# A gate's bias row added by six fp32r products in place of three fp32 products

### Which function is being tuned?

```python
h = rmsnorm(x, ln_pre)
y = fox_mixer(h, fox_w_in, fox_b_f, fox_w_out)    # attention with forget gates, times silu(z), @ w_out
x = x + rmsnorm(y, ln_post)
gate = sigmoid(x @ ple_w_gate + ple_b_gate)
x = x + (p @ ple_w_proj) * gate
```

### What was edited?

The bias row is split into two fp32r parts, as the other operands are: ScalarE copies it (and a row of ones) to fp32r in `p_split`, VectorE subtracts. Each of the three fp32 products becomes two fp32r products, of the ones with the high and with the low part. The two parts are kept in row 0 of the softmax buffer `lp`, which is declared twice at one address, as fp32 and as fp32r. TensorE waits for the low part in place of the load.

```diff
--- before.py
+++ after.py
@@ -254,7 +254,6 @@
         xqt = sb("xqt", [P, 2, KT, P], F32R)
         wraw = sb("wraw", [P, 3, D], F32)
         wsp = sb("wsp", [P, 2, 2, D], F32R)
-        lp = sb("lp", [P, 2, T], F32)
         cb = sb("cb", [P, 2, T], F32)
         mask_sb = sb("mask_sb", [P, T], F32)
         rstd_b = sb("rstd_b", [P, T], F32)
@@ -275,6 +274,15 @@
         nmax = sb("nmax", [P, HEADS], F32)
         rsum = sb("rsum", [P, HEADS], F32)
         rinv = sb("rinv", [P, HEADS], F32)
+
+
+        def shared(name, shape):
+            with nc.sbuf_tensor(name, shape, F32) as first:
+                pass
+            return first, sb(name + "_split", shape, F32R)
+
+        ones_r = sb("ones_r", [1, P], F32R)
+        lp, lp_w = shared("lp", [P, 2, T])
         ps = ctx.enter_context(nc.psum_tensor("ps", [P, 8, HALF], F32))
 
         def f32(ap):
@@ -303,6 +311,7 @@
         p_raw, p_sp = cb[:, 0, 0:PLE], kt_[:, 1, :, 0:PLE].rearrange("p s (k n) -> p s k n", k=PK)
         x1, yg, work = v[:, 2], v[:, 3], v[:, 4]
         xq_last, g_post_b, b_row = mask_sb, v[:, 5], cb[0:1, 1]
+        b_sp = (lp_w[0:1, 0], lp_w[0:1, 1])
 
         x_in = [sem(f"x_in{k}") for k in range(KT)]
         w_in = {r: sem(f"w_in_{r}") for r in raw_place}
@@ -328,6 +337,7 @@
             "pt_hi", "pt_lo"))
         (vs_hi, vs_lo, pv_done, folded, rinv_set, o_summed, oz_set, oz_turned, oz_hi, oz_lo) = map(sem, (
             "vs_hi", "vs_lo", "pv_done", "folded", "rinv_set", "o_summed", "oz_set", "oz_turned", "oz_hi", "oz_lo"))
+        (b_hi, b_lo) = map(sem, ("b_hi", "b_lo"))
         (y_ready, y_squared, y_scaled, ycol_dve, ycol_act, x1_set, x1_turned, x1_hi, x1_lo, ple_ready, g_ready, g_sig,
          g_mul, g_add) = map(sem, (
              "y_ready", "y_squared", "y_scaled", "ycol_dve", "ycol_act", "x1_set", "x1_turned", "x1_hi", "x1_lo",
@@ -637,10 +647,11 @@
                     turn(ps[:, OT, 3 * P:4 * P], oz[:], ident[:]).then_inc(oz_turned, 1)
                 elif what == "gate_bias":
                     n = a[0]
-                    pe.wait_ge(b_in, 16)
+                    pe.wait_ge(b_lo, 1)
                     pe.wait_ge(*((oz_set, HEADS), (pt_lo, HEADS - 1), (y_scaled, 1))[n])
                     part = FINISH[n]
-                    mm(ps[:, G_BANK[n], 0:part.stop - part.start], ones[0:1, :], b_row[:, part], start=True, stop=False)
+                    for h in range(2):
+                        mm(ps[:, G_BANK[n], 0:part.stop - part.start], ones_r[:], b_sp[h][:, part], start=(h == 0), stop=False)
                 elif what == "x1_turn":
                     n = a[0]
                     pe.wait_ge(x1_set, n + 1)
@@ -749,6 +760,10 @@
                     act.wait_ge(p_in, 16)
                     act.wait_ge(logits_ready, HEADS)
                     A(p_sp[:, 0].rearrange("p k n -> p (k n)"), p_raw, ACT.Copy).then_inc(p_hi, 1)
+                    act.wait_ge(b_in, 16)
+                    act.wait_ge(turned, HEADS)
+                    A(ones_r[:], ones[0:1], ACT.Copy).then_inc(b_hi, 1)
+                    A(b_sp[0], b_row, ACT.Copy).then_inc(b_hi, 1)
                 elif what == "k_drain":
                     pr, n = a
                     act.wait_ge(k_whole, 2 * pr + n + 1)
@@ -909,6 +924,8 @@
                     dve.wait_ge(p_hi, 1)
                     tt(p_sp[:, 1].rearrange("p k n -> p (k n)"), p_raw,
                        f32(p_sp[:, 0].rearrange("p k n -> p (k n)")), ALU.subtract).then_inc(p_lo, 1)
+                    dve.wait_ge(b_hi, 2)
+                    tt(b_sp[1], b_row, f32(b_sp[0]), ALU.subtract).then_inc(b_lo, 1)
                 elif what == "k_drain":
                     pr, n = a
                     i = 2 * pr + n
```

### Where does the old version spend its time?

How to read it: one execution, slowest core, us unless ns; L and a number is a source line. 1 busy time by engine, 2 the same in 40 slices (tenths; PEclk the granted TensorE clock), 3 DMA queues, 4 the chain that set the end, 5 groups by cost and what they waited for, 6 DMA issues and landing times.

```text
span 310.7 us, 4220 instructions; the slowest of 8 cores (303.4 to 310.7 us)
## 1 busy us (share of the span) xinstructions
PE 297.8 (96%) x1646; PEld 256.3 (82%) x1646; DVE 156.3 (50%) x234; ACT 146.8 (47%) x220; POOL 128.0 (41%) x68
## 2 busy tenths in 40 slices
PE   8899999999999999999999999999999997939995
PEld 8899999999999888878878787878878785825585
DVE  1593312465711675646463445455364569636353
ACT  1663814856013768255362533616263545745370
POOL 1000000092203346662828466593828379526500
PEclk9999999999999999999999999999999999985589
DMA  5999396037284388814142240435251254798001
GB/s 140 308 323 323 102 295 206 25 107 217 76 250 157 124 253 276 224 69 137 67 126 79 42 162 4 137 133 138 67 134 70 90 172 142 200 310 320 2 0 69
DMA packets 14550, 47.21 MB, mean 152 GB/s; under 512 B 1841, under 2 KB 2737, under 8 KB 14530
## 3 DMA queue, kind: packets, MB, share of 16 engines
q1 hardware_dynamic: 14098, 46.68, 47.9%
q10 hardware_dynamic: 432, 0.27, 0.7%
HBM read 46.34 MB, written 0.59 MB: 151 GB/s over the span
## 4 chain that ended last, share of the span: by engine, by line
PE 88%; DMA 6%; issue 2%; DVE 2%; ACT 1%; SPq 0%; ACTq 0%; DVEq 0%
PE ps L565 44%; PE ps L500 29%; PE ps L609 4%; PE ps L594 4%; PE ps L625 3%; DMA wraw<-w_units 3%; DMA v<-x_t 2%; PE ps L643 1%; PE ps L633 1%; DVE lp L930 1%; PE ps L649 1%; ACT L671 0%; PE ps L520 0%; PE ps L580 0%; DVE wsp L807 0%
## 5 line engine op out<-in xcount | busy, mean ns | idle before, releaser
L565 PE MATMUL ps<-xh,wsp 128*128 128x512 f32 x224 | 79.1, 409 | 0.0
L565 PEld LDWEIGHTS ps<-xh,wsp 128*128 128x128 f32 x224 | 42.1, 188 | 9.3 <-issue 0.4
L500 PE MATMUL ps<-wsp,xh 128*128 128x336 f32 (+2 forms) x192 | 45.2, 320 | 1.3 <-DVE xl L824 1.3
L565 PE MATMUL ps<-xl,wsp 128*128 128x512 f32 x112 | 44.0, 393 | 0.0
L470 POOL TENSOR_TENSOR cb<-cb,mask_sb 128x1024 f32<-128x1024 f32 x16 | 42.2, 2659 | 0.0
L447 POOL TENSOR_TENSOR wsp<-wraw,wsp 128x1024 fp32r<-128x1024 f32 (+1 forms) x10 | 22.6, 2264 | 45.9 <-ACT wsp L667 45.9
L500 PEld LDWEIGHTS ps<-wsp,xh 128*128 128x128 f32 x192 | 33.1, 188 | 1.6 <-issue 1.6
L447 POOL TENSOR_TENSOR pt<-wraw,pt 128x768 fp32r<-128x768 f32 (+1 forms) x2 | 6.0, 3002 | 68.1 <-ACT pt L667 68.1
L769 ACT ACTIVATE lp<-lp,nmax 128x1024 f32<-128x1024 f32 x16 | 18.5, 1154 | 28.4 <-DVE nmax L930 27.8
L500 PE MATMUL ps<-wsp,xl 128*128 128x336 f32 (+2 forms) x96 | 30.7, 320 | 0.0
L930 DVE CUSTOM_DVE_ANT_0 lp<-ps,cb 128x1024 f32<-128x1024 f32 x16 | 19.4, 1219 | 17.4 <-PE ps L594 17.4
(11 more groups left out here) (172 smaller groups left out, 590.8 us busy)
## 6 DMA issues: line engine op xcount, KB each, us to landing
wraw<-w_units SPq DMA_DIRECT2D x30, 512.0 KB, 4.9
cb<-scratch SPq DMA_DIRECT2D x16, 512.0 KB, 4.7
v<-x_t SPq DMA_DIRECT2D x7, 512.0 KB, 11.6
v<-w_units SPq DMA_DIRECT2D x5, 512.0 KB, 12.1
lp<-x_n SPq DMA_DIRECT2D x4, 512.0 KB, 8.0
cb<-x_n SPq DMA_DIRECT2D x4, 512.0 KB, 10.0
wraw<-w_units SPq DMA_DIRECT2D x4, 384.0 KB, 7.0
lp<-w_units SPq DMA_DIRECT2D x3, 512.0 KB, 5.4
```

The costliest lines, as they stand in the source:

```text
L500: m = mm(ps[:, t, 0:w], (xh, xl)[S_HALF[e]][:, k, t * P:(t + 1) * P], w_split(u, M_HALF[e])[:, k % 2 * w:(k % 2 + 1) * w], start=(k == 0 a ...
L565: i = mm(ps[:, bank, 0:rhs.shape[-1]], lhs, rhs, start=(first and e == 0 and kind != "G"), stop=(last and e == MMS - 1))
```

### What were the times without the change?

| what | value |
|---|---|
| time, median of 3 runs | 311.35 us (310.44 to 311.72) |
| the profiled execution's own time | 312.55 us |
| its span on the slowest core (core 5) | 310.7 us |
| spans of the other seven cores | 303.4 to 306.4 us |
| TensorE busy, of the span | 297.8 us (96%) |
| VectorE, ScalarE, GpSimd busy | 156.3, 146.8, 128.0 us |
| mean granted clock of core 5; of the others | 0.967; 0.977 to 0.989 |

### Did it help?

Slower: a run takes 0.92% more time than it did.

| what | before | after |
|---|---|---|
| time, median | 310.89 us (20 runs) | 313.77 us (20 runs) |
| ratio after to before, 95% interval | | 1.0092 (1.0062 to 1.0123) |
| the profiled execution's own time | 312.55 us | 314.02 us |
| its spans by core | 303.4 to 310.7 us | 304.4 to 312.2 us |
| slowest core, its mean granted clock | core 5, 0.967 | core 4, 0.956 |

The change makes the kernel 0.9% slower. Medians are of all runs; ratios and their intervals leave out the runs in which cores of one die ran at a lower clock than the others, and where cores 4 to 7 did so in every run, of the kernel before too (the splitting alone, the copy of the first gate unit put first, GpSimd behind two sums, and the first of the two runs with the splitting moved ahead), the mean span of cores 0 to 3 is compared.

The account below looks back on a forecast made before the run. TensorE was taken to bound slowest core 5 in the last 30 us; 2.5 us saved, only 1.25 with a late clock (310.1), an earlier clock and a 306.7 floor gave about 307 or 308; predicted 309.0, range 306.6 to 311.6.

Parts of the forecast that it names:

- The three bias additions shrink by 2.5 us at the low clock.: Core 5's TensorE chain, last 30 us: fp32r products take 1.84 us for 4.30; 1.25 us left if clock rises at 297.
- The clock recovers earlier on the worst core, as it did on another core after nine fp32r products in a row.: Core 5's tail: shorter additions often let the clock rise earlier; a core recovering like core 1 ends at 306, not 310.7.
- Cores at full clock get about 1 us longer from ScalarE's copies and become the floor under the gain.: Cores like core 3, hanging on squares of y and VectorE's sums (2.98 us), go from 305.7 to 306.7 us.
- The other side: a late clock and a wait for the split row, 312.3 us.: Late clock, TensorE waiting for the split row: 2.2 us against 1.25 saved gives 312.3; chance of slower 0.11.

Follow-up runs that it names:

- the first of the two runs with the splitting moved ahead: Changed kernel with the bias row's splitting moved ahead into time when ScalarE and VectorE waited for a load; cores 0 to 3 took 0.4 us less (plus or minus 0.8) than before.

### Why was the prediction wrong?

The prediction was 309.0 us and faster; the kernel got slower, from 310.89 to 313.77 us, ratio 1.0092 (1.0062 to 1.0123).

**The main cause.** The change put two ScalarE copies of the bias row (0.29 and 1.04 us) ahead of ScalarE's copy of the first unit of gate weights. GpSimd's subtraction for that unit starts when this copy is done, so it ran later and was still going when VectorE came to a small step of the norm, one number for each token: on the slowest core that took 0.40 us in place of 0.22. So VectorE reached the first of the four sums that make up x1 0.07 us after GpSimd had begun its second subtraction; in the kernel before it was 0.11 us ahead of it. Both sums then waited behind GpSimd, one subtraction each: 5.07 us for the pair where it was 3.0 before. TensorE, which needs the sums, idled 2.06 and 1.62 us, and its clock fell to 0.50 and stayed there for the first part of the gate product. This happened on five of eight cores, on those whose clock stood at 1.00 when the sums came. They need 27.0 to 28.8 us from the last split of the attention output to the end, where the three others need 23.9 to 24.2 and the kernel before 24.0 to 25.7 on seven cores.

Three changes test this. With the same copies and the fp32 products of before, five of eight cores again had the pair at 5.05 to 5.15 us, and the mean span of cores 0 to 3 rose by 1.8 us (plus or minus 1.2). With the change whole and one wait added that keeps GpSimd's second subtraction behind the first sum, the ratio was 0.9998 (0.9956 to 1.0040). And with the splitting of the bias moved ahead into idle time, the pair took 3.0 us on every core and the ratio was 1.0014 (0.9970 to 1.0059): it is the place of the splitting that costs, not the new products.

VectorE was not held longer in sum: in this stretch it was busy for 18.4 to 18.9 us on the five cores, and for 18.6 to 19.0 us before on the three cores at full clock. On those, the third sum and VectorE's split of the fourth gate unit took 2.26 and 3.38 to 3.41 us beside GpSimd; on the five cores after they took 0.47 and 1.23. The holds moved to the first sums, where TensorE stood still 3.7 to 4.4 us in this stretch ahead of its last product, against 1.3 to 3.0 us before, and the clock was at 0.50 for about 7 to 10 us on all five, against about 3 us on two of three cores before. How much of the loss is the pause and how much the clock was not measured apart.

The Trainium skill, page "SBUF — State Buffer", section "Who interferes with whom", states that a VectorE instruction with two SBUF inputs contends with a GpSimd instruction that reads SBUF, that the ports the two share are an exclusive lock, and that issue order decides who blocks. The traces agree: a sum that starts 0.07 us late ends 0.28 us behind GpSimd's subtraction, 2.57 us after its start, where it takes 0.47 us alone; and the scaling of y, which has one input in PSUM, keeps its 0.69 us beside a GpSimd subtraction.

**"The three bias additions shrink by 2.5 us at the low clock."** The mechanism was right, the size too large. At the low clock the first addition, forecast at 0.92 us, took 1.15, and one of half the columns, forecast at 0.46, took 0.72: 2.6 us for the three in place of 4.3, a gain of 1.7 us. Where only the first ran at the low clock (two cores after, four before), they took 1.15, 0.43 and 0.43 us after, 2.00, 0.62 and 0.62 before: 1.2 us less. On the three cores with the pair at 3.0 us the stretch to the end is about 1 us shorter than on the two cores of before that had the same clock (24.0 against 24.9 and 25.1).

**"The clock recovers earlier on the worst core, as it did on another core after nine fp32r products in a row."** This failed. Where TensorE ran through, the clock rose at the same place as before (a mean of 0.67 against 0.64 in the two microseconds from 286); on the five others the new idle time brought it down once more. The reason given did not hold in the trace of before either: the slowest core, too, had run nine such products in a row (4.14 us), and its clock stayed at 0.50. And the step rested on one execution, whose long stretch at 0.50 was taken for the usual slowest core.

**"Cores at full clock get about 1 us longer from ScalarE's copies and become the floor under the gain."** This is the step that turned the sign. The delay itself was sized well: the first sum starts 4.5 to 4.9 us after the last split of the attention output, where cores at full clock had 3.9 before. But the prediction carried the sums along at 2.98 us "beside GpSimd", as if that number belonged to the sum. It belonged to an order of two starts 0.11 us apart, and a delay that falls on GpSimd and not equally on VectorE can turn it. The cores that should have been the floor have the five longest ways to the end in the kernel after.

**"The other side: a late clock and a wait for the split row, 312.3 us."** This came near in size, for another reason: with the splitting alone and no such wait in the kernel, the mean span still rose by 1.8 us.

**What stays open.** The copies delay the squares of y as well, and with them the first sum by 0.6 to 1.0 us on the five cores. No run takes this delay away and leaves the sums at 5.07 us, or keeps it with the sums at 3.0 us and nothing else held, so its share in the loss is not known. With the splitting moved ahead the shorter products save time in the trace (1.15, 0.56 and 0.43 us on one core, where they took 2.00, 0.62 and 0.62 before), but the ratio of 1.0014 (0.9970 to 1.0059) shows no gain; a gain of 0.3% would just lie inside this interval. Where it goes was not tried.

### What carries over to other kernels?

A VectorE duration measured beside GpSimd is a duration of that order of starts: look up which of the two began first and by how much, and price the other order too before moving any work on an engine that feeds either of them. Splitting an operand to save TensorE time belongs where the splitting engines wait anyway, not ahead of copies that others wait for. And when one such meeting is taken away, look for the next: with GpSimd held behind two sums the pair took 0.88 us and cores 0 to 3 were still 1.1 us slower than before. Count TensorE's idle time and its clock over the whole end of the kernel, not the one operation that was freed.

### What did the runs show of the hardware that was not expected?

- A difference of 0.2 us in when two engines start decided 2.1 us on VectorE: the small step of the norm at 0.34 us or more and the pair of sums at 5.05 us or more came together on ten of the sixteen cores of the two profiles with the splitting in place and no added wait, and neither on the six others.
- A VectorE operation of one element per partition is held too (0.38 to 0.40 us in place of 0.22 in the kernel after).
- A ScalarE copy of a single row of 1024 columns took 1.04 us, as much as one of 128 rows (1.04 to 1.05): the rows in an operand did not count.
